# Prompt attention: the order of ScalarE's exponentials and PSUM copies

## The diff under test

ScalarE's exponentials become a function `exps(i)`. It is called for unit 0 at the start, and then, in unit i, for unit i+1, ahead of unit i's copies. The four instructions and their waits are the same; only their place in ScalarE's list is another. The lists of the other engines are unchanged.

```diff
+                def exps(i):
+                    act.wait_ge(*at("nb", i))
+                    if i >= 2:
+                        n = KB_AT[(i - 2, UNITS[i - 2][0])]
+                        act.wait_ge(*at("pt_ps", n))
+                    W = (UNITS[i][0] + 1) * 128
+                    for j in range(4):
+                        nc.scalar.activation(Pb[i % 2][:, j, 0:W], PS[:, j, 0:W], ACT.Exp, bias=NBi[i % 2][:, j:j + 1], scale=SCALE,
+                                                      accum_out=SUMi[i % 2][:, j:j + 1]).then_inc(*step("act", "exp", i))
+
                 for i, (qt, jp, br) in enumerate(UNITS):
                     if jp == 0 and br == 0:
                         act.wait_ge(*at("cmp_sub", qt))
                         nc.scalar.activation(SCm, SCm, ACT.Exp).then_inc(*step("act", "cmp_exp", qt))
                         for x in range(2):
                             stall_act(act, stall_cmp(qt, x))
-                    act.wait_ge(*at("nb", i))
-                    if i >= 2:
-                        n = KB_AT[(i - 2, UNITS[i - 2][0])]
-                        act.wait_ge(*at("pt_ps", n))
-                    W = (qt + 1) * 128
-                    for j in range(4):
-                        nc.scalar.activation(Pb[i % 2][:, j, 0:W], PS[:, j, 0:W], ACT.Exp, bias=NBi[i % 2][:, j:j + 1], scale=SCALE,
-                                                      accum_out=SUMi[i % 2][:, j:j + 1]).then_inc(*step("act", "exp", i))
+                    if i == 0:
+                        exps(0)
+                    if i + 1 < len(UNITS):
+                        exps(i + 1)
                     for kb in range(qt + 1):
                         n = KB_AT[(i, kb)]
                         if n % 2:
```

## The computation

```python
def band_attend(q, k, v, q_pos, k_pos):
    ...
    s = jnp.einsum('bqgjd,bkgd->bgjqk', qg, k).astype(jnp.float32) * A_SCALE
    rel = q_pos[:, None] - k_pos[None, :]
    mask = (rel >= 0) & (rel < WINDOW) & (k_pos[None, :] >= 0)
    p = jax.nn.softmax(jnp.where(mask, s, NEG), axis=-1)
    o = jnp.einsum('bgjqk,bkgd->bqgjd', p.astype(v.dtype), v)
...
def combine_branches(a_gate, o_cmp, o_sel, o_win):
    g = jax.nn.sigmoid(a_gate.astype(jnp.float32)).reshape(B, T, 3, A_HEADS, 1)
    o = g[:, :, 0] * o_cmp + g[:, :, 1] * o_sel + g[:, :, 2] * o_win
```

## The kernel as it stood

| | before |
|---|---|
| time, median of 3 runs | 1763.02 us (1762.18 to 1764.18) |
| profiled execution: its time / its span | 1754.64 us / 1752.9 us |
| TensorE matmul busy | 1571.8 us (90%) |
| VectorE busy | 746.6 us (43%) |
| ScalarE busy | 269.0 us (15%) |
| granted TensorE clock, whole run | 0.927 |

### Its profile

One profiled execution on the slowest core, in us unless ns is written; L12 is line 12 of the kernel. 1 busy time (PEld: TensorE's weight loads), 2 busy tenths in 40 slices (PEclk: granted clock), 3 DMA queues, 4 the chain that ended last, 5 costly groups with the idle time before them and its releaser, 6 DMA issues.

```text
span 1752.9 us, 26348 instructions
## 1 busy us (share of the span) xinstructions
PE 1571.8 (90%) x10933; PEld 1290.5 (74%) x10933; DVE 746.6 (43%) x1299; ACT 269.0 (15%) x521; POOL 100.1 (6%) x184
## 2 busy tenths in 40 slices
PE   4999899999999897889977899759988999999994
PEld 3887699987866686667654688646877888888883
DVE  4226774334555712434342100130227665456654
ACT  1014201110332102233332010100011000000001
POOL 0000000000000003000000222301000000000000
PEclk9999999999998988999898887759999999999997
DMA  4223210010230156612210456443321230312211
GB/s 154 73 82 87 75 32 28 29 50 28 85 105 24 60 195 152 122 61 85 70 52 19 139 192 197 128 122 109 140 96 49 97 144 9 135 49 97 84 61 49
DMA packets 67929, 156.14 MB, mean 89 GB/s; under 512 B 13425, under 2 KB 32946, under 8 KB 66498
## 3 DMA queue, kind: packets, MB, share of 16 engines
q1 hardware_dynamic: 42194, 97.01, 16.7%
q0 software_dynamic: 16400, 48.43, 9.0%
q10 hardware_dynamic: 9216, 9.02, 1.5%
HBM read 140.52 MB, written 18.04 MB: 90 GB/s over the span
## 4 chain that ended last, share of the span: by engine, by line
PE 83%; DVE 9%; ACT 4%; issue 2%; DMA 2%; POOL 0%; ACTq 0%; DVEq 0%; POOLq 0%
PE PS L2059 23%; PE PS L250 19%; PE PS L240 13%; PE PS L1681 4%; PE PS L1765 2%; PE PS L1709 2%; PE PS L1430 1%; PE PS L1405 1%; PE PS L1436 1%; PE PS L573 1%; PE PS L585 1%; PE PS L586 1%; ACT arena L1465 1%; DMA arena<-gate_rows 1%; PE PS L265 1%
## 5 line engine op out<-in xcount | busy, mean ns | idle before, releaser
L240 PE MATMUL PS<-xn,ring 128*128 128x260 f32 x1152 | 279.3, 397 | 18.5 <-DVE xn L332 5.8
L2059 PE MATMUL PS<-arena 128*128 128x260 f32 x1208 | 275.7, 382 | 0.0
L240 PEld LDWEIGHTS PS<-xn,ring 128*128 128x128 f32 x1152 | 222.5, 197 | 62.7 <-DVE xn L332 6.6
L2059 PEld LDWEIGHTS PS<-arena 128*128 128x128 f32 x1208 | 229.6, 190 | 35.4
L250 PE MATMUL PS<-xn,ring 128*128 128x260 f32 x928 | 206.0, 385 | 1.5 <-DVEq L259 1.5
L250 PEld LDWEIGHTS PS<-xn,ring 128*128 128x128 f32 x928 | 177.2, 191 | 29.0 <-DVEq L259 1.6
L250 PE MATMUL PS<-arena,ring 128*128 128x260 f32 x512 | 120.2, 397 | 2.2 <-DVE arena L1964 1.6
L250 PEld LDWEIGHTS PS<-arena,ring 128*128 128x128 f32 x512 | 100.9, 199 | 18.9 <-DVE arena L1964 2.0
L2059 PE MATMUL PS<-xn,arena 128*128 128x260 f32 x304 | 74.8, 390 | 8.1 <-DVE xn L2117 8.1
L1681 PE MATMUL PS<-arena 128*128 128x256 f32 x256 | 73.6, 457 | 2.4 <-DVE arena L1821 2.4
L2059 PEld LDWEIGHTS PS<-xn,arena 128*128 128x128 f32 x304 | 58.7, 194 | 18.4 <-issue 8.4
(11 more groups left out here) (466 smaller groups left out, 2140.3 us busy)
## 6 DMA issues: line engine op xcount, KB each, us to landing
ring<-in_w SPq DMA_DIRECT2D x73, 512.0 KB, 3.6
ring<-in_w_up SPq DMA_DIRECT2D x28, 512.0 KB, 4.3
arena<-in_pages SPq DMA_DIRECT2D x64, 192.0 KB, 3.8
arena<-in_pages POOLq DMA_DIRECT2D x64, 192.0 KB, 3.8
arena<-in_w_up SPq DMA_DIRECT2D x16, 512.0 KB, 4.3
gate_rows<-gst ACTq DMA_DIRECT2D x24, 260.0 KB, 3.9
arena<-gate_rows POOLq DMA_DIRECT2D x24, 260.0 KB, 3.3
ring<-in_w SPq DMA_DIRECT2D x24, 256.0 KB, 2.9
```

The lines of the kernel that those rows point to most:

```text
L240: ins = nc.tensor.matmul(PS[:, 2 * bank + half, 0:HALF], weight(g, k), XN[:, k, half * HALF:(half + 1) * HALF], start=k == 0, stop=k == KT ...
L2059: ins = nc.tensor.matmul(product_ps(n, x), w[:, k * 128:(k + 1) * 128], src[:, k, :], start=k == 0, stop=k == kts - 1)
```

## Forecast, written ahead of the run

TensorE was taken to bound the prompt attention (busy 235.72 of 281 us). Waits removed, higher clock and late copies summed as -36 - 11 + 16 = -31 us, about 1732 us, range 1715 to 1752.

## On the chip

New time over old: 0.9873, so faster.

The changed kernel takes 1741.68 us (median of 4 executions, 1738.83 to 1742.43) where the kernel before takes 1762.6: a ratio of 0.9873 with a 95% interval of 0.9857 to 0.9889, or 20.9 us less. The profiled execution took 1740.98 us. In the new file ScalarE's exponentials are line 1461, its probability copy is 1480, VectorE's last step of the bias is 1552 and its scaling 1568; TensorE's lines keep their numbers up to 1436.

A forecast was written before the change was run, and what follows sets the result against it.

The forecast's parts named there:

- Waits removed: Prompt attention: TensorE's waits for the next unit's exponentials (29.4 us) and for scaled probabilities (6.3) nearly vanish, 35.7 us.
- Higher clock: TensorE in the prompt attention: fewer gaps raise its clock, at 1.8 us per slow score batch, saving 8 to 14 us.
- Late copies: Exponentials ahead of each unit's first ScalarE copy make TensorE wait about 1 us on average over 16 units, 16 us.
- one case as a copy 2 us late: Copy made at 922.46: exponentials to 923.1 and the sigmoid's table load to 924.4 delay it some 2 us.
- The strongest way to slower: Every unit's copy waits 2.85 + 1.28 us: 66 us lost against 47 gained, 1782 us; chance of slower 0.04.

The follow-up runs named there:

- second trace: The kernel before, unchanged, run again for another trace; measured 1765.49 us (1763.18 to 1772.39), ratio 1.0006.

## Afterwards

### Why the prediction was right

The main cause of the 20.9 us is the one forecast: ScalarE's exponentials for the next unit no longer stand behind the copies of the unit before, so TensorE, which needs their score banks free, hardly idles for them between units. The stage is the prompt attention, from its first score product to the first matmul of the sample stage. In two executions that both wait for a late transfer, the gate row below (1763.76 us before and 1740.98 after), TensorE's wait for the exponentials falls from 29.8 to 4.0 us, and that for the scaled probabilities from 6.3 to 2.1. The stage falls from 306.9 to 279.8 us. Of these 27.1 us, 20.4 lie in the last query tile (97.7 to 77.3) and 6.7 in the first (52.4 to 45.7); the third brings 0.3 (76.5 to 76.2), and in the second a gain of 2.6 is outweighed by a loss of 2.9 at the gate row's wait.

Two more kernels, the spread pair, are the old and the new order with that late transfer out of the way: eight copies of the window cache no longer stand ahead of the gate row's load in GpSimd's list. Their stages take 297.2 and 272.9 us, their times are 1755.57 and 1735.64 us.

The steps of the forecast, one by one:

- **Waits removed, forecast 35.7 us.** Measured 30.0 (25.8 + 4.2). This is the term that was most mis-sized. The forecast took the whole of both waits, 29.4 and 6.3 us, but 4.0 us of the first is the wait of the first boundary, since unit 0's exponentials have no earlier unit to be moved into, and 2.1 us of the second stayed.
- **Higher clock, forecast 8 to 14 us.** TensorE's granted clock in the stage rises from 0.89 to 0.94, between its levels of 1.2 and 2.4 GHz, and its busy time falls by 12.4 us (251.23 to 238.81) for the same matmuls. In the spread pair it falls by 7.7 (249.68 to 242.02). So it lies inside the forecast in the first pair and just under it in the second.
- **Late copies, forecast 16 us.** TensorE's wait for ScalarE's copies rises by 8.0 us (5.4 to 13.4), and a new wait for the sigmoids of the filler adds 5.3. The forecast had seen one case as a copy 2 us late; it became a wait of 3.81 us, because exponentials, table load and sigmoid all came first. Putting the first copy ahead of the exponentials in the last two tiles, with the window copies spread, takes 17 us off the stage (272.9 to 255.8): 8.7 us of idle time and 8.4 us of TensorE's busy time. Without the spread the same edit takes 8.9 us of idle time off those two tiles, but only 0.8 us of busy time (134.21 to 133.42). So the waits were priced about right, at 13.3 us; what they cost in clock as well is not settled.
- **Not in the forecast: the gate row.** While TensorE would wait for a copy it does filler work, and one such product waits until VectorE has merged an earlier one with a gate row, 260 KB that GpSimd loads behind eight copies of the window cache. VectorE uses the row 58 to 67 us after the stage's start in the five traces with the copies ahead of it, with no pattern by ScalarE's order. So what the change saves in the first tile is partly or mostly waited away: 2.9 of 6.7 us in the pair above, and 5.6 of 6.6 us against a trace of the changed kernel with the exponentials of units 0 to 4 put back in their old places: its first tile is 6.6 us slower, that filler product ends 1.0 us later, and its time is the same within the intervals (1743.3 us, ratio 0.9858, against 0.9873). This wait is as old as the kernel (8.6 us in its second trace). The trace that the forecast was read from had it at 0.9 us, so the sum could not hold it; the width of the range covered the loss.

The sum was -31 us. In the spread pair the stage changes by -24.3 us: -29.6 for the waits removed (35.7 us before, 6.1 after), +13.3 for late copies and sigmoids, -7.7 for the clock, with 0.3 left over. The gap to the forecast is the 6.1 us of waits that stayed and 3.3 us less from the clock, less the 2.7 us by which the late copies' waits were overpriced. The strongest way to slower, a whole batch and a table load ahead of every unit's copy, did not come about: most copies still fall under the filler products.

What stays open: the stage is 27.1 us shorter in the two traces that both wait for the gate row, the timed difference is 20.9. In the trace after the stage began 5.8 us later (686.4 against 680.6), with a lower granted clock in the code ahead of it (0.92 against 0.97 between 400 and 600 us). That code is the same in all kernels. In all eight traces the granted clock there is 0.95 to 0.97 where the stage begins by 681.0 us, and 0.92 or 0.93 where it begins later. A late start came with the old order too (687.6 with the copies spread) and an early one with the new order (680.5 with the copy first), so the order does not set it; what does was not found, nor how often either happens in the timed executions.

### What to carry to other kernels

When one engine both feeds a chain (exponentials) and serves a buffer on its side (PSUM copies), put the feed as early as its input allows, but let a copy that another engine is about to wait for go first; a function table that changes between them is part of the bill. Before pricing a change from one trace, compare that execution's time with the timed ones: here it was almost 7 us faster than the fastest of them, and one DMA wait of 8.6 us was almost missing in it (0.9 us). And a saving ahead of a wait for a transfer can be worth little until the transfer is moved too (1.0 of 6.6 us here): spreading eight copies in a queue was worth 10 us to the old order (1765.3 to 1755.6).

### What the runs showed of the hardware

- A 260 KB gate row, issued at 731.62 us behind the window copies, was used at 747.29: 15.7 us, where such rows land in 3.3 us in the median of the kernel's first trace. The Trainium skill, "DMA: Bandwidth & Descriptors", section "Two DMAs through the same engine are not ordered", says that within one queue of one DMA engine descriptors start in order; this agrees, and with the copies behind the row instead of ahead of it only 0.8 us of the wait is left. How much of the 15.7 us is order and how much is shared bandwidth no run separates.
- The copies also held GpSimd itself: it issued seven of them at once and stood 42.88 us before the eighth, so that the row's load was issued 51.0 us after the stage's start (731.62 - 680.6), where with the copies behind the rows it was issued at 27.3 (714.90 - 687.6).
- The same wait did not always cost the same clock. Behind a wait of 1.84 us for a sigmoid, the 16 products of the filler took 5.46 us in the changed kernel (granted clock 0.70) and 3.77 us (1.00) with units 0 to 4 in their old places; behind a later wait of 0.68 us it was the other way about, 3.77 and 5.46. With the copies spread, the stage had 10 us less of one wait but 3.2 us more busy time. Behind the gate row's filler the rest of the stage took 210.3 us in the changed kernel and 215.5 with units 0 to 4 in their old places, with the same instructions and the same waits.
